# Layer 1's weight stream of a two-layer mixer kernel over four buffers instead of two, with its neighbouring loads and gathers re-ordered

## The edit

Layer 1's weights go as one stream of 26 chunks (22 input chunks, then output chunks 1 to 4) over four homes: the two ring slots, the place of `xT` (free once the core's own tokens are copied from it) and one spare slot in `pt`. Output chunks 0, 5, 6 and 7 are loaded whole to other places as those come free. In both layers one gather is issued after each half chunk instead of several in a row, and the waits on GpSimd's queue move with them. In layer 1 the second chunk of the up-query weights is loaded to where u lies, as soon as the first tiles are done; the cached memory and the sample's states are loaded when the recurrence's exponents are out, instead of after the last projection tile and the recurrence; two later tiles and one state product move ahead of the masked products and of the turned tiles; the mixer values and a gate step move a few pages later in the page loop. In layer 0 the output tiles' halves are taken in another order at the end (5b, 7a, 6b, 7b for 7a, 5b, 6b, 7b).

```diff
-SPARE_AT = (8, 13)
 NO_SECOND = (AT_QK, AT_V, RING_IN.index(21), RING_IN.index(NO_TILE // 2))
-def loads_of(at, a, l=0):
-    skipped = (AT_QK, AT_V, *SPARE_AT) if l == LAST else ()
-    return len([i for i in range(at % 2, at + 1, 2) if not (a and i in NO_SECOND or i in skipped)])
+def loads_of(at, a):
+    return len([i for i in range(at % 2, at + 1, 2) if not (a and i in NO_SECOND)])
+HOMES = 4
+STREAM_IN = (*range(12), *range(17, 22), *range(12, 17))
+STREAM_OUT = range(R_OUT + 1, R_OUT + 5)
+STREAM = (*STREAM_IN, *STREAM_OUT)
+ML_AT, KR_AT, LAT_AT = 8, 8, 16
+def has_half(i, a):
+    return not a or STREAM[i] not in (NO_TILE // 2, IN_TILES // 2)
+def last_loads(i, a):
+    return len([k for k in range(i % HOMES, i + 1, HOMES) if has_half(k, a)])
...
-TURN_AT, VALUES_AT, VALUES_TURN_AT = 4, 6, 8
+TURN_AT, VALUES_AT, VALUES_TURN_AT = 4, 8, 11
...
-        out_slots = [ring[:, 0, :], ring[:, 1, :], out_spare[:, 0:SLOT], out_spare[:, SLOT:2 * SLOT]]
+        homes = [ring[:, 0, :], ring[:, 1, :], xT[:, :, :].rearrange("p k t -> p (k t)")[:, 0:SLOT],
+                 out_spare[:, SLOT:2 * SLOT]]
+        out_homes = [out_spare[:, 0:SLOT], homes[2], homes[3], homes[0], homes[1], uT[:, 0:SLOT], big[0], big[1]]
...
+                if l == LAST:
+                    sp.wait_ge(*pj_mm(l, FIRST_TILES))
+                    sp.dma_start(uT[:, 0:1152], d["weights"][CHUNKS * l + R_UQ + 1][:, 0:1152]).then_inc(mem_in.sem, 16)
+                for c in range(1 if l == LAST else 2):
                     sp.wait_ge(*big_used(l, 3 + c))
                     load_big(l, R_UQ, c, 1152)
...
+                def load_cache():
+                    sp.dma_start(memk, one("memk", l)).then_inc(mk_in.sem, 16)
+                    sp.dma_start(uT[:, 1024:2048], one("memv", l)).then_inc(mv_in.sem, 16)
                 sp.wait_ge(*r_out(l, 1))
                 sp.dma_start(one("o_kr", l), QR[0:ROPE, 2, :]).then_inc(saved.sem, 16)
                 sp.wait_ge(*g_scan(l, 1))
                 sp.dma_start(one("o_m", l), mT[0:4, :]).then_inc(saved.sem, 16)
+                if l == LAST:
+                    sp.wait_ge(*seg_out(l, 1))
+                    load_states(l)
+                    load_cache()
                 sp.wait_ge(*tok_mm(l, 7))
                 load_gate_rows(emm, 12, 4, mt_in)
-                sp.wait_ge(*pj_mm(l, IN_TILES))
-                sp.dma_start(memk, one("memk", l)).then_inc(mk_in.sem, 16)
-                sp.dma_start(uT[:, 1024:2048], one("memv", l)).then_inc(mv_in.sem, 16)
+                if l < LAST:
+                    sp.wait_ge(*pj_mm(l, IN_TILES))
+                    load_cache()
                 sp.wait_ge(*ry_mm(l, 12))
-                load_states(l)
-                if l == LAST:
+                if l < LAST:
+                    load_states(l)
+                else:
...
-            def in_chunk(l, at):
-                n = RING_IN[at]
-                before = at - 2
-                if l == LAST:
-                    if at in SPARE_AT:
-                        pool.wait_ge(*(pj_mm(l, TILE_ORDER.index(2 * RING_IN[SPARE_AT[0]] + 1) + 1) if at == SPARE_AT[1] else
-                                       layer_free(l, 0)))
-                        pool.dma_start(out_slots[3], d["weights"][CHUNKS * l + n]).then_inc(early_in.sem, 16)
-                    if at in (AT_QK, AT_V, *SPARE_AT):
-                        return
-                    if before in (AT_QK, AT_V, *SPARE_AT):
-                        before -= 2
...
+            def gather_rotary(l, j):
+                if j == 0:
+                    pool.wait_ge(rows_in.sem, 1)
+                    pool.wait_ge(*rot_mm(l, 0))
+                if j < PAGES // 2:
+                    gather(kr[:, j, :], "krope", kr_rows[:, l, j:j + 1], kr_in)
+            def gather_by_feature(l, j):
+                if j == 0:
+                    pool.wait_ge(*n_in(l, 3))
+                if j < PAGES:
+                    gather(latT[:, j, :], "latT", lat_rows[:, l, j:j + 1], latT_in[j // 4])
+            def gather_by_token(l, j):
+                if j >= 2:
+                    pool.wait_ge(*k_mm(l, 2 * j - 2))
+                gather(latN[:, j, :], "lat", lat_rows[:, l, j:j + 1], latN_in)
...
-            def last_chunk(m):
-                for a in range(2):
-                    half_chunk(LAST, AT_OUT + m, R_OUT + m, a, o_mm(LAST, m - 3))
-            def spare_chunk(m):
-                pool.wait_ge(*(tok_mm(LAST, 7) if m < 4 else o_mm(LAST, m - 3)))
-                pool.dma_start(out_slots[m % 4], d["weights"][CHUNKS * LAST + R_OUT + m]).then_inc(spare_in[m % 2].sem, 16)
+                    free = pj_mm(0, TILE_ORDER.index(2 * RING_IN[at - 2] + a) + 1)
+                half_chunk(0, at, R_OUT + m, a, free)
+            def stream_half(i, a):
+                if i < 2:
+                    pool.wait_ge(*(o_mm if a else o_half)(LAST, i - 1))
+                elif i == 2:
+                    pool.wait_ge(*own_ready(0, 1))
+                elif i == 3:
+                    pool.wait_ge(*layer_free(LAST, 0))
+                else:
+                    tile = min(2 * STREAM[i - HOMES] + (a if has_half(i - HOMES, a) else 0), IN_TILES - 1)
+                    pool.wait_ge(*pj_mm(LAST, TILE_ORDER.index(tile) + 1))
+                w, u = slice(a * 1024, (a + 1) * 1024), i % HOMES
+                pool.dma_start(homes[u][:, w], d["weights"][CHUNKS * LAST + STREAM[i]][:, w]).then_inc(
+                    (slot_in[u] if u < 2 else home_in[u - 2])[a].sem, 16)
+            def whole_chunk(m, done):
+                pool.dma_start(out_homes[m], d["weights"][CHUNKS * LAST + R_OUT + m]).then_inc(done.sem, 16)
+            def first_layer():
+                for at in range(12):
+                    in_chunk(at)
+                step = 0
+                for at in range(12, AT_OUT + 2):
+                    for a in range(2):
+                        if at >= AT_OUT:
+                            out_half(at - AT_OUT, a)
+                        elif a == 0:
+                            in_chunk(at)
+                        if step < PAGES // 2:
+                            gather_rotary(0, step)
+                        else:
+                            gather_by_feature(0, step - PAGES // 2)
+                        step += 1
+                pool.wait_ge(*fin_saved(0, 48))
+                for j in range(PAGES):
+                    gather_by_token(0, j)
+                for m in range(2, 6):
+                    out_half(m, 0)
+                for m in range(2, OUT_TILES):
+                    out_half(m, 1)
+                    if m > 2 and m + 3 < OUT_TILES:
+                        out_half(m + 3, 0)
+            def last_layer():
+                step = 0
+                for i in range(len(STREAM)):
+                    if i == ML_AT:
+                        for n, at, wide in ((RING_IN[AT_QK], 0, 1024), (RING_IN[AT_V], 1024, 512)):
+                            pool.dma_start(out_spare[:, at:at + wide], d["weights"][CHUNKS * LAST + n][:, 0:wide]
+                                           ).then_inc(ml_in.sem, 16)
+                    if i == len(STREAM_IN) + 1:
+                        pool.wait_ge(*tok_mm(LAST, 7))
+                        whole_chunk(0, ml_in)
+                    for a in range(2):
+                        if has_half(i, a):
+                            stream_half(i, a)
+                            if KR_AT <= i < LAT_AT:
+                                gather_rotary(LAST, step)
+                                step += 1
+                            elif i >= LAT_AT:
+                                gather_by_feature(LAST, step - 2 * (LAT_AT - KR_AT))
+                                step += 1
+                pool.wait_ge(*fin_saved(LAST, 48))
+                for j in range(PAGES):
+                    if j == PAGES // 2 + 1:
+                        pool.wait_ge(*mem_mm(LAST, 3))
+                        whole_chunk(5, kr_in)
+                        pool.wait_ge(*k_mm(LAST, PAGES))
+                        whole_chunk(6, latT_in[0])
+                    gather_by_token(LAST, j)
+                pool.wait_ge(*k_mm(LAST, 2 * PAGES))
+                whole_chunk(7, latT_in[1])
...
-            for l in range(DEPTH):
-                for at in (0, 1, 8, *range(2, 8), 9, 10, 11, 13) if l == LAST else range(12):
-                    in_chunk(l, at)
-                def gather(to, table, rows_, done):
-                    pool.indirect_dma_start(
-                        out=to, out_offset=None, in_=d[table],
-                        in_offset=bass.IndirectOffsetOnAxis(ap=rows_, axis=0)).then_inc(done.sem, 16)
-                if l == LAST:
-                    pool.wait_ge(*layer_free(l, 0))
-                    for n, first_, wide in ((RING_IN[AT_QK], 0, 1024), (RING_IN[AT_V], 1024, 512)):
-                        pool.dma_start(out_spare[:, first_:first_ + wide], d["weights"][CHUNKS * l + n][:, 0:wide]
```

(127 more changed lines are left out.)

36 lines of the change are left out of this document (15 added, 21 removed).

## The computation

```python
def mixer_layer(lp, x, pos, k_pos, mem_k, mem_v, past_lat, past_kr, ...):
    u = rms_norm(x, lp['norm_g'])
    proj = u @ lp['w_in']
    (z, xbc_raw, dt_raw, xm_raw, i_raw, f_raw, o_raw,
     cq_raw, ckv_raw, kr_raw, xq_raw) = jnp.split(proj, split_at, axis=-1)
    ...
    ya, ssm_h = ssd_scan(xa, dt, a, ba, ca, h0)
    ...
    q_m = jnp.einsum('blhd,hde->blhe', xmc, lp['w_mq'])
    k_m = jnp.einsum('blhd,hde->blhe', xmc, lp['w_mk']) * ML_HEAD_DIM ** -0.5
    hb, ml_c, ml_n, ml_m = mlstm_scan(q_m, k_m, v_m, log_i, log_f, ...)
    ...
    c_q = rms_norm(cq_raw, lp['q_norm_g'])
    qf = jnp.einsum('blr,rhd->blhd', c_q, lp['w_uq'])
    ...
    k_nope = rms_norm(jnp.einsum('bkr,rhd->bkhd', all_lat, lp['w_uk']), lp['kn_nope_g'])
    yc = mla_attention(q_nope, q_rope, pos, k_nope, all_kr, all_lat, k_pos, lp['w_uv'])
    ...
    s = jnp.einsum('blhd,bmhd->bhlm', xq, mem_k) * X_HEAD_DIM ** -0.5
    yd = jnp.einsum('bhlm,bmhd->blhd', jax.nn.softmax(s, axis=-1), mem_v)
    y = jnp.concatenate([ya, yb, yc, yd], axis=-1) @ lp['w_out']
    return x + y, new_state

for l in range(DEPTH):                                   # DEPTH = 2
    past_lat = cache_mla_latent[l, page_table]           # 16 pages of 128 tokens for each decode token
    past_kr = cache_mla_krope[l, page_table]
    ...
y_prompt = rms_norm(hp, final_norm_g)
```

## Baseline

| | us |
|---|---|
| median of 3 runs | 628.68 (624.88 to 633.71) |
| the profiled execution | 627.3 |
| its span, slowest core (core 1) | 625.5 |
| spans of the 8 cores | 608.6 to 625.5 |
| PE busy | 580.6 (93%) |
| PE weight loads busy | 444.0 (71%) |
| DVE / ACT / POOL busy | 239.0 / 179.2 / 141.4 |
| moved by DMA | 103.08 MB, mean 165 GB/s |

### Profiler output for the unedited kernel

The page is one execution under the profiler, slowest core; times in us unless marked ns, Lnnn a source line. Parts: engine busy times, 40 slices in busy tenths (PEclk is TensorE's granted clock), DMA queues, the critical chain, the costliest instruction groups (busy, mean ns, idle before and its releaser), DMA issues.

```text
span 625.5 us, 7915 instructions; the slowest of 8 cores (608.6 to 625.5 us)
## 1 busy us (share of the span) xinstructions
PE 580.6 (93%) x3013; PEld 444.0 (71%) x3013; DVE 239.0 (38%) x707; ACT 179.2 (29%) x411; POOL 141.4 (23%) x197
## 2 busy tenths in 40 slices
PE   5999999999999999997999989999898987997896
PEld 3888878577877787885878878886564535775742
DVE  3322666011245555546522123224661342424431
ACT  2021532022226332483610000116122350244521
POOL 1111111002242142133301111111300456214420
PEclk9999999999999999997999999999889995997999
DMA  8765793463243146251224448658954856592343
GB/s 188 221 202 149 207 306 110 152 205 115 83 107 130 34 113 208 92 180 58 76 68 127 143 131 276 184 189 207 306 214 149 292 171 215 134 378 82 92 167 129
DMA packets 31400, 103.08 MB, mean 165 GB/s; under 512 B 5582, under 2 KB 8446, under 8 KB 28802
## 3 DMA queue, kind: packets, MB, share of 16 engines
q0 software_dynamic: 19728, 71.32, 36.7%
q1 hardware_dynamic: 11058, 30.21, 15.9%
q10 hardware_dynamic: 576, 1.05, 0.4%
HBM read 97.43 MB, written 5.12 MB: 164 GB/s over the span
## 4 chain that ended last, share of the span: by engine, by line
PE 78%; DMA 10%; DVE 4%; ACT 3%; another core or an unknown queue 2%; issue 1%; DVEq 1%; SPq 1%; ACTq 0%
PE ps L701 27%; PE ps L1407 9%; PE ps L798 7%; DMA ring<-in_weights 5%; PE ps L967 4%; PE ps L943 4%; DMA states<-in_mlC 3%; PE ps L737 2%; PE ps L729 2%; PE ps L1423 2%; PE ps L1008 2%; PE ps L660 2%; DMA xT<-in_xT 1%; PE ps L1043 1%
## 5 line engine op out<-in xcount | busy, mean ns | idle before, releaser
L701 PE MATMUL ps<-uT,ring 128*128 128x257 f32 x832 | 188.4, 381 | 2.4 <-ACT pt L1620 1.1
L701 PEld LDWEIGHTS ps<-uT,ring 128*128 128x128 f32 x832 | 155.6, 190 | 29.7 <-issue 6.0
L527 POOL DMA_DIRECT2D ring<-in_weights x105 | 57.1, 546 | 386.8 <-PE ps L701 208.1
L798 PE MATMUL ps<-wk,lat 128*128 128x260 f32 (+1 forms) x256 | 65.4, 408 | 3.4 <-ACT QR L1536 3.4
L1407 PE MATMUL ps<-pt,ring 128*128 128x257 f32 x256 | 57.7, 383 | 2.5 <-DMA ring<-in_weights 2.1
L798 PEld LDWEIGHTS ps<-wk,lat 128*128 128x128 f32 x256 | 50.8, 205 | 11.9 <-ACT QR L1536 3.6
L1407 PEld LDWEIGHTS ps<-pt,ring 128*128 128x128 f32 x256 | 47.9, 189 | 10.7 <-DMA ring<-in_weights 2.5
L581 POOL DMA_INDIRECT lat<-in_lat,lat_rows x32 | 31.4, 980 | 62.3 <-PE ps L798 29.5
L1495 ACT ACTIVATE scr<-ps,ones_and_eps 128x514 f32<-128x514 f32 (+5 forms) x16 | 11.7, 733 | 91.0 <-PE ps L709 46.8
L581 POOL DMA_INDIRECT lat<-in_latT,lat_rows x32 | 32.4, 1012 | 8.8 <-issue 8.8
L1606 ACT ACTIVATE pt<-ps 128x257 f32<-128x257 f32 x18 | 6.9, 383 | 89.7 <-PE ps L701 89.7
(11 more groups left out here) (500 smaller groups left out, 751.2 us busy)
## 6 DMA issues: line engine op xcount, KB each, us to landing
ring<-in_weights POOLq DMA_DIRECT2D x104, 512.0 KB
lat<-in_weights SPq DMA_DIRECT2D x8, 1024.0 KB, 6.8
pt<-in_weights POOLq DMA_DIRECT2D x6, 1024.0 KB, 11.6
lat<-in_weights SPq DMA_DIRECT2D x4, 576.0 KB, 4.7
lat<-in_memT SPq DMA_DIRECT2D x2, 1024.0 KB, 7.3
wsm<-in_wsm SPq DMA_DIRECT2D x2, 1024.0 KB
states<-gatescr SPq DMA_DIRECT2D x2, 1024.0 KB, 7.8
pt<-gatescr SPq DMA_DIRECT2D x4, 512.0 KB, 6.4
```

The lines of the kernel that those rows point to most:

```text
L527: pool.dma_start(ring[:, at % 2, a * 1024:a * 1024 + wide], weights[:, a * 1024:a * 1024 + wide]).then_inc(slot_in[at % 2][a].sem, 16)
L701: last = mm(ps[:, bank, 0:T], w[:, k, :], u3[:, k, :], start=k == 0, stop=k == KT - 1)
L798: last = mm(ps[:, 2 * (j % KEY_SETS) + half, 0:260 - first], latT[:, j, c * P:(c + 1) * P], wk[:, 2 * c + half, first:260], start=c == 0, ...
```

## Forecast, written ahead of the run

TensorE, busy 580.6 of 625.5 us, was taken to bound the kernel. Ring 2.5, up-query chunk and output order 4.3, states 4.1 make 10.9 us; less 1 us for new waits, 628.7 - 9.9 = 618.8 us, between 610 and 628.

## On the chip

The edit saved 3.1% of the run time.

The changed kernel took 608.65 us (median of 4 runs, 608.05 to 609.78); the kernel before took 627.64 us (median of 4, 624.88 to 633.71) beside it. The ratio is 0.9687, with a 95% interval of 0.9613 to 0.9761: faster by about 19 us, where 9.9 were forecast, and just outside the forecast range of 610 to 628. Some executions of every kernel are some per cent longer, with a lower granted clock on the cores of one die: the medians and ranges in this text include them, the ratios don't.

The account below looks back on a forecast made before the run.

Parts of the forecast that it names:

- six waits: TensorE's waits for query parts, later tiles, up-query chunk, layer 0's last output tile and layer 1's page loop; together 12.7 us.
- the ring's term: Layer 1: query parts wait 3.6 us for ring slots, later tiles 1.4; half of these 5.0 us counted as won.
- attention wait of 3.4 us: A wait of TensorE in attention, 3.4 us, that the forecast said the change doesn't touch.
- The argument for halving: From 420 to 450 us DMA is at 0.86 of its share; weights and rotary gathers now share the stretch; 2.5 us.
- the early load of the states: Head of layer 1's page loop: states issued some 8 us earlier; two thirds of 6.1 us won, 4.1 us.
- The order of layer 0's output tiles: Layer 0's last output tile waits 2.1 us for its half; one more half tile between wins all of it.
- The wait for the up-query weights' second chunk: Layer 1's up-query product waits 2.2 us for this chunk; loading it to an earlier free place wins all of it.
- The clock term: Sixteen matmuls behind the states' wait took 6.40 us at 0.62 clock, about 3.7 at full; up to 2.7 us back.
- The warning: GpSimd's one queue stands at waits in a new order: 6 us of new waits, 3 won, about 632 us; slower by over 2% 0.07.
- 1 us off: Taken from the forecast win of 10.9 us for new waits of single gathers.

## Afterwards

### Why the prediction was too small

**What bounds the kernel was right.** The forecast said that the win can only be what TensorE waits for and what its clock loses behind a wait. (It speaks of six waits; its sum has five terms for them.) TensorE was busy for 580.6 us before and 571.0 after, on the slowest cores, and the stages that shortened are those in which it waited.

**The main cause is the depth of the weight stream.** The stream over four homes alone, with the page steps, the late state loads, the up-query chunk and the output order all put back, took 608.22 us, as much as the whole change (608.65) and 20.5 us less than the kernel before on that chip (628.75). With the same stream, but each chunk asked for only two chunks ahead, the shortest run took 630.41 us, no better than the kernel before on its chip (631.14). Of that loss 5.1 us lie in the attention stage of layer 1 (from the up-query product to the mLSTM products) and 6.2 in its page loop, where the stream had won 7.9 and 7.0; another 11.4 lie in layer 1's first tiles, a stage that takes 60.8 us in the kernel before and 60.3 with the stream, so the stream had won next to nothing there. Placing the gathers singly in the kernel before gave a ratio of 0.9957 with an interval up to 1.0000, and grouping them again in the changed kernel left 608.75 us, with the attention stage 2.6 us longer. So the gathers aren't the main cause; at most some 2 us are theirs.

**How the 19 us come together.** The stream alone gives 20.5 us. The page steps, the output order and the up-query chunk give 7.6 more: with them and with the states asked for late the kernel took 600.66 us. The early load of the states takes 8 back.

**Step that failed: the ring's term, 5.0 us halved to 2.5.** It was too small for three reasons. First, it read the ring waits on the slowest core only: 3.6 us at the query parts and 1.4 at the later tiles. On the other cores the later tiles waited for more, up to 7.7 us (core 4); inside the attention stage alone it is 4.1 us in the mean of the 8 cores, and nothing after the change. The time of the kernel is that of the slowest core, and once one core is mended the next one sets it. Second, it had no clock in it. The forecast priced the clock behind one wait only, that for the states, at 2.7 us. In the attention stage the granted clock was 0.82 to 0.96 before and 1.00 after on every core, and TensorE's busy time for the same work fell from 32.7 to 29.1 us, while its standing fell from 6.9 to 1.7. That stage fell by 8.8 us, from 39.6 to 30.8, where 2.5 for the ring were forecast. Third, it left out what the chunks' loads did to others: the states' second load took 15.2 to 18.6 us before and 9.8 to 13.6 with the stream alone, and the page loop behind it won 7.0 us. It left the attention wait of 3.4 us untouched, too, and that one went.

**The argument for halving was half right.** It said that DMA was already at 0.86 of its share from 420 to 450 us, so that deeper buffers would crowd other loads. On the eight cores the share in this stretch was 0.74 to 0.95 before and is 0.95 to 0.98 now, so there was room. But one load did pay: the first 1 MB of the memory's value weights landed in 9.8 to 10.7 us before and in 12.2 to 16.4 after, and TensorE now waits for it for 1.7 to 5.9 us on every core. The stage of the memory's keys and values grew from 39.0 to 40.6 us although its waits for the ring and for the up-query weights had gone.

**Step that was missing: the probabilities' wait.** The kernel before waited 2.2 and 4.2 us on its slowest core, in layer 1's and in layer 0's page loop, for the memory's probabilities, because two gate products of 1.22 us stood ahead of a copy of 0.16 us on VectorE. The change moves these steps, and the forecast's sum had no term for it, nor for layer 0's page loop at all, which fell from 40.1 to 36.3 us. On the kernel before these steps alone are worth 9 us (619.53 against 628.75). In the changed kernel putting them back left 608.60 us: the two page loops grew by 5.0 us in the mean, and the stage with the wait for the gate rows was 4.3 us shorter in that run, for a reason that isn't shown.

**Step that had the wrong sign: the early load of the states, taken as 4.1 us won.** The wait at the head of layer 1's page loop did go, and its clock came back: that loop fell from 42.3 to 33.9 us, 5.0 of it waiting and 3.5 busy time. But the early load didn't do most of it: with the states asked for as late as before the loop takes 35.0 us. The likely reason is that the output chunks no longer crowd their load; with the chunks asked for only two ahead it took 12.5 to 17.1 us again. And the early load costs more than it wins: it stands ahead of a load of gate rows on the same queue, which then took 18.3 us instead of 5.8 on one core, and 15.0 or more instead of 6.7 or less on the others that show it. TensorE waited 9.8 us for what needs them, and worked at a granted clock of 0.50 behind it. With this part put back the changed kernel takes 600.66 us, 8 us less. The Trainium skill, on its page "DMA: Bandwidth & Descriptors", section "Queues, rings and completion order", says that one queue row has its own ring on each DMA engine and that an engine takes turns between rows packet by packet; by that the gate rows would be held up both by what stands ahead in their own row and by the weights in the other. The two landing times agree with it: GpSimd's queue asks for the same chunks in both kernels, and the loads ahead in the gate rows' own queue are what differs. How much of the 12.5 us each of the two parts has, no run here tells.

**What was right.** The order of layer 0's output tiles was forecast to save 2.1 us and that stage is 2.5 us shorter in the changed kernel, and 64.3 us, as before, with the order put back. The wait for the up-query weights' second chunk (2.2 us) has gone, and stays when the chunk is put back (3.8 us on one core); its worth in the whole time wasn't measured alone. The clock term was right in kind: 16 matmuls behind the wait for the states took 6.40 us at a clock of 0.62, and that stretch is granted 1.00 now. It was small because the clock was lost in more places than that one. The Trainium skill, "TensorE: Matmul & The Clock Gate", Part 1, says that the clock has two levels, full and half, by how busy the engine was; the trace agrees, with 1.00 in busy stretches and 0.50 right behind the new wait; values between are means of a stretch.

**The warning was half right.** The forecast named the strongest way to be wrong as new waits from GpSimd's queue or "the output chunks together with the states". New waits did come, where the forecast took 1 us off: 1.6 to 9.8 us for the gate rows' product and 1.7 to 5.9 for the memory's value weights. But both loads are on SyncE's queue. The first cost some 8 us, which left a win of 19 instead of turning it round.

### What to carry to other kernels

Read the waits on every core before you size a term: a change that helps all cores is worth what the stage loses on the mean or the worst of them, not on the one that happened to end last. Read the granted clock of the stage beside its waits: here it was worth as much as two thirds of the waiting. A load that is asked for early isn't free: look which load behind it on the same queue is needed first. Here asking later won 8 us back; an order with the needed load ahead wasn't tried. When buffers get deeper, the loads that shared the crowded moment gain as well; count them.

### What the runs showed of the hardware that was not expected

- A 512 KB load took 5.0 to 6.7 us with nothing ahead of it on its queue, and 15.0 to 18.3 us with 1.5 MB asked for up to 8.5 us earlier on the same queue, while the core's DMA moved 295 GB/s (core 0, 515 to 535 us). The other queue asked for the same chunks in both kernels.
- DMA could be used more than it was: from 420 to 450 us its share was 0.74 to 0.95 on the eight cores, at 206 to 317 GB/s, and with chunks asked for four ahead it is 0.95 to 0.98, at 280 to 315 GB/s. The price was a 1 MB load on the other queue, which landed in 12.2 to 16.4 us instead of 9.8 to 10.7.
- Waits of 1 to 4 us, spread over a stage that is otherwise busy, cost clock as well: on core 3 the attention stage was granted 0.83 over 48 us, and TensorE was busy in it for 34.98 us; at 1.00 the same work took 29.34.
